# Order of gate, side work and heads in tiles 8 to 10, score banks, and the sigmoid of the LRU in a hybrid encoder block

### What is the reference?

```python
f = swiglu(rms_norm(h, g_ffn1_pre), w_ffn1_gate, w_ffn1_up, w_ffn1_down)      # D_FF = 2816
h = h + 0.5 * rms_norm(f, g_ffn1_post)
m = hybrid_mixer(rms_norm(h, g_mix_pre), ...)   # concat(y_lru, y_mla) @ w_out
h = h + rms_norm(m, g_mix_post)
f = swiglu(rms_norm(h, g_ffn2_pre), w_ffn2_gate, w_ffn2_up, w_ffn2_down)
h = h + 0.5 * rms_norm(f, g_ffn2_post)

def rg_lru(x, w_a, b_a, w_x, b_x, lam):         # x: after a causal convolution of width 4
    r = sigmoid(blockdiag(x, w_a) + b_a)
    i = sigmoid(blockdiag(x, w_x) + b_x)
    log_a = -8.0 * r * softplus(-lam)
    a = exp(log_a)
    mult = sqrt(-expm1(2.0 * log_a))
    u = mult * (i * x)
    # h[t] = a[t] * h[t-1] + u[t];  y_lru = h * gelu(gate)
```

### What does the change do?

In rounds 7 to 9 ScalarE does the gate of a slot, after the first half of the slot's exponentials, ahead of the side work, and the second half of them behind it. VectorE does the side work ahead of the heads' normalisation. In slots 0 to 21 of these rounds the scores use banks 3 and 4 alone; side matmuls near attention use banks 0, 1, 2 and 5. The attention of tiles 0 and 1 begins one slot earlier. The LRU's sigmoid, (1 + tanh(x/2)) / 2, is no longer written out by VectorE but folded into scale and bias of the functions that follow. The LRU of tile i begins at v = 25 for i < 5 and at v = 19 after that, instead of v = 18, and its steps are drawn together..

```diff
+LAST = 53
@@ attention_steps
-            slots = [(n, s) for s in (range(5, 14), range(5, 15), range(10, 19))[a]]
+            slots = [(n, s) for s in (range(4, 14), range(4, 15), range(10, 19))[a]]
@@ by_tanh
-    return n >= NT or n == NT - 1 and 5 <= s < 14
+    return n >= NT or n == NT - 1 and 4 <= s < 14
@@ pre_units
-    out += lru_units(i, v - 18)
+    out += lru_units(i, v - lru_start(i))
+def lru_start(i):
+    return 25 if i < NT - 3 else 19
@@ active
-    if 0 <= n - 2 < NT and SLOTS + s < TAIL:
+    if 0 <= n - 2 < NT and SLOTS + s < LAST:
@@ unit_order
-                banks, beside = (0, 1, 2), (3, 4, 5) if near else (3, 4, 5, 6, 7)
-                if n == NT + 1 and s >= 22:
-                    beside = banks
+                banks, beside = (0, 1, 2), (0, 1, 2, 5) if near else (3, 4, 5, 6, 7)
...
-                put_attention((3, 4, 5), a, t)
+                put_attention((3, 4) if n <= NT + 1 and s < 22 else (3, 4, 5), a, t)
@@ ScalarE, lru_step (called with v - lru_start(i) - 6 * c)
                         e.activation(out=RR[b], in_=bank(("br", i, c)), func=AF.Tanh, scale=0.5, bias=CL[:, 8 + c:9 + c])
                         e.activation(out=II[b], in_=bank(("bi", i, c)), func=AF.Tanh, scale=0.5, bias=CL[:, 12 + c:13 + c]).then_inc(s_th, 1)
+                        e.wait_ge(s_th, q + 1)
+                        e.activation(out=AA[b], in_=RR[b], func=AF.Tanh, scale=CL[:, c:c + 1], bias=CL[:, c:c + 1]).then_inc(s_ac, ac.tick())
+                        e.wait_ge(s_ac, ac.n)
+                        e.activation(out=RR[b], in_=RR[b], func=AF.Exp, scale=CL[:, 4 + c:5 + c], bias=CL[:, 4 + c:5 + c]).then_inc(s_ea, 1)
                     elif k == 8:
-                        e.wait_ge(s_sig, q + 1)
-                        e.activation(out=AA[b], in_=RR[b], func=AF.Tanh, scale=CL[:, 4 + c:5 + c]).then_inc(s_ac, ac.tick())
-                        e.wait_ge(s_ac, ac.n)
-                        e.activation(out=RR[b], in_=RR[b], func=AF.Exp, scale=CL[:, c:c + 1]).then_inc(s_ea, 1)
-                    elif k == 10:
                         e.wait_ge(s_em, q + 1)
                         e.activation(out=RR[b], in_=RR[b], func=AF.Ln, scale=-1.0).then_inc(s_ac, ac.tick())
                         e.wait_ge(s_ac, ac.n)
-                        e.activation(out=RR[b], in_=RR[b], func=AF.Exp, scale=0.5).then_inc(s_mu, 1)
+                        e.activation(out=RR[b], in_=RR[b], func=AF.Exp, scale=0.5, bias=LN_HALF[:, 0:1]).then_inc(s_mu, 1)
@@ ScalarE, rounds 7 to 15
-                        for i, v in active(n, s):
-                            first_part(i, v)
                         if s == 0 and n > NT:
                             down_out(n - 1, 7)
...
                                 e.activation(out=SG[J % 2], in_=bank(("g", n, s)), func=AF.Silu).then_inc(s_si, 1)
+                        for i, v in active(n, s):
+                            first_part(i, v)
+                        if s < 22:
                             probs(a, half, t1)
@@ VectorE, constants
-                    e.tensor_scalar(out=CL[:, 0:4], in0=P_, scalar1=-8.0, scalar2=None, op0=ALU.mult)
+                    e.tensor_scalar(out=CL[:, 0:4], in0=P_, scalar1=-2.0, scalar2=None, op0=ALU.mult)
@@ VectorE, lru_step
                     elif k == 7:
-                        e.wait_ge(s_th, q + 1)
-                        e.tensor_scalar(out=RR[b], in0=RR[b], scalar1=0.5, scalar2=0.5, op0=ALU.mult, op1=ALU.add)
-                        e.tensor_scalar(out=II[b], in0=II[b], scalar1=0.5, scalar2=0.5, op0=ALU.mult, op1=ALU.add).then_inc(s_sig, 1)
-                    elif k == 9:
                         e.wait_ge(s_ea, q + 1)
...
-                    elif k == 11:
-                        e.tensor_tensor(out=II[b], in0=II[b], in1=CV[b], op=ALU.mult).then_inc(s_vc, vc.tick())
+                    elif k == 9:
+                        e.scalar_tensor_tensor(out=II[b], in0=II[b], scalar=1.0, in1=CV[b], op0=ALU.add, op1=ALU.mult).then_inc(s_vc, vc.tick())
```

More of the change, by code:

```diff
@@ L420, in build @@
         GP = sb("GP", [128, 24], F32)
+        LN_HALF = sb("LN_HALF", [128, 1], F32)
         LT = sb("LT", [128, 24], F32)
@@ L586, in build @@
         s_cv = sem("s_cv")
-        s_sig = sem("s_sig")
         s_em = sem("s_em")
@@ L774, in early_attention @@
                         load_early_queries(a)
-                    if s == 3:
+                    if s == 2:
                         e.wait_ge(s_qr, 8 * (a + 6))
@@ L979, in first_part @@
                         e.dma_start(out=Vd[i, s, :, :], in_=VS[s % 2]).then_inc(d_vs[s % 2], 16)
-                    if v >= 29 and (v - 29) % 6 == 0 and (v - 29) // 6 < 4:
-                        c = (v - 29) // 6
+                    if (v - lru_start(i) - 9) % 6 == 0 and 0 <= (v - lru_start(i) - 9) // 6 < 4:
+                        c = (v - lru_start(i) - 9) // 6
                         e.wait_ge(s_yl, 4 * i + c + 1)
@@ L1467, in first_part @@
                     for c in range(4):
-                        lru_step(i, c, v - 18 - 6 * c)
+                        lru_step(i, c, v - lru_start(i) - 6 * c)
                 def lru_step(i, c, k):
@@ L1592, in constants @@
                     e.memset(HS[:], 0.0)
+                    e.memset(LN_HALF[:], math.log(0.5))
                     e.memset(HALO[:], 0.0)
```

### What did one profiled run look like?

One profiled execution on the slowest core, in us unless ns is written; L12 is line 12 of the kernel. 1 busy time (PEld: TensorE's weight loads), 2 busy tenths in 40 slices (PEclk: granted clock), 3 DMA queues, 4 the chain that ended last, 5 costly groups with the idle time before them and its releaser, 6 DMA issues.

```text
span 3156.2 us, 46738 instructions; the slowest of 8 cores (3138.4 to 3156.2 us)
## 1 busy us (share of the span) xinstructions
PE 2828.2 (90%) x12760; PEld 1280.4 (41%) x12760; DVE 1579.1 (50%) x2282; ACT 1808.1 (57%) x2964; POOL 281.1 (9%) x399
## 2 busy tenths in 40 slices
PE   7899898989999986976796789999999999999997
PEld 3344343434344432432342344444444444444443
DVE  4245656555546547555664535545435425424542
ACT  2245657575657563555453657467487487588321
POOL 1102021111102020020012010000000000000000
PEclk9999999999999997998898899999999999999999
DMA  9996757575656663552356154634624524523664
GB/s 174 227 242 168 210 162 207 159 202 148 194 155 194 174 175 83 189 166 86 120 160 184 69 143 146 202 118 133 215 80 136 179 76 132 164 69 103 200 212 147
DMA packets 187597, 497.36 MB, mean 158 GB/s; under 512 B 27480, under 2 KB 33368, under 8 KB 186124
## 3 DMA queue, kind: packets, MB, share of 16 engines
q1 hardware_dynamic: 165208, 411.42, 41.6%
q0 software_dynamic: 21568, 81.91, 12.6%
q10 hardware_dynamic: 576, 1.05, 0.1%
HBM read 446.15 MB, written 109.90 MB: 176 GB/s over the span
## 4 chain that ended last, share of the span: by engine, by line
PE 60%; DVE 13%; DMA 10%; ACT 8%; issue 7%; POOL 1%; DVEq 0%; ACTq 0%; SPq 0%; POOLq 0%
PE ps L1194 20%; PE ps L1209 16%; PE ps L1165 7%; PE ps L1174 6%; PE ps L1219 6%; DVE AR L1806 3%; PE ps L1284 3%; DMA AR<-gu1b 2%; DMA AR<-gu 2%; DVE AR L1660 2%; DMA AR<-dn 2%; DMA AR<-h 1%; DVE AR L1663 1%; PE ps L1138 1%; DVE AR L1858 1%
## 5 line engine op out<-in xcount | busy, mean ns | idle before, releaser
L1194 PE MATMUL ps<-AR 128*128 128x512 bf16 x5632 | 1395.8, 388 | 105.3 <-DVE AR L1858 38.7
L1194 PEld LDWEIGHTS ps<-AR 128*128 128x128 bf16 x5632 | 555.2, 100 | 784.4 <-issue 194.6
L1209 PE MATMUL ps<-AR 128*128 128x512 bf16 x2816 | 714.4, 380 | 6.2 <-DMA AR<-dn 5.4
L1396 ACT ACTIVATE AR<-ps 128x512 bf16<-128x512 f32 (+3 forms) x1152 | 624.4, 567 | 155.8 <-PE ps L1165 119.3
L1165 PE MATMUL ps<-AR 96*128 96x512 bf16 (+4 forms) x1152 | 426.8, 370 | 113.6 <-ACT AR L1396 104.6
L1174 PE MATMUL ps<-AR 128*96 128x512 bf16 (+3 forms) x1152 | 427.5, 371 | 5.4 <-DVE AR L1809 5.4
L1209 PEld LDWEIGHTS ps<-AR 128*128 128x128 bf16 x2816 | 274.6, 98 | 322.8 <-issue 16.1
L1858 DVE SCALAR_TENSOR_TENSOR AR<-AR,ps 128x512 f32<-128x512 f32 x185 | 127.0, 687 | 456.8 <-ACT AR L1556 455.6
L1806 DVE RECIPROCAL AR<-ps 32x512 f32<-32x512 f32 x64 | 214.6, 3353 | 182.0 <-PE ps L1174 180.6
L1830 DVE TENSOR_TENSOR AR<-AR,ps 128x512 bf16<-128x512 f32 x154 | 105.5, 686 | 329.6 <-ACT AR L1514 175.6
L1219 PE MATMUL ps<-AR 128*128 128x512 bf16 x896 | 214.7, 391 | 35.0 <-DVE AR L1746 30.0
(11 more groups left out here) (140 smaller groups left out, 2213.4 us busy)
## 6 DMA issues: line engine op xcount, KB each, us to landing
AR<-gu2b SPq DMA_DIRECT2D x176, 512.0 KB, 4.0
AR<-gu1b SPq DMA_DIRECT2D x132, 512.0 KB, 5.7
AR<-dn2b SPq DMA_DIRECT2D x128, 352.0 KB, 3.1
AR<-dn1b SPq DMA_DIRECT2D x112, 352.0 KB, 3.4
h<-AR SPq DMA_DIRECT2D x128, 256.0 KB, 4.1
AR<-h SPq DMA_DIRECT2D x128, 256.0 KB, 4.7
AR<-xT SPq DMA_DIRECT2D x116, 256.0 KB, 6.5
AR<-woutb SPq DMA_DIRECT2D x32, 512.0 KB, 4.8
```

The lines of the kernel that those rows point to most:

```text
L1194: ins = e.matmul(ps, lhsT=Wv[:, o:o + 128], rhs=XN[kc], start=kc == 0, stop=kc == 7)
L1209: ins = e.matmul(ps, lhsT=Wv[:, o:o + 128], rhs=HID[j], start=j == 0, stop=j == 21)
L1396: e.activation(out=pt(a, t)[:, qlo:T], in_=ps[:, qlo:T], func=AF.Exp, scale=SCALE).then_inc(s_p, 1)
```

### What were the times without the change?

| what | value |
| --- | --- |
| time, median of 3 runs | 3150.42 us (3144.94 to 3495.15) |
| profiled execution, its own time | 3158.83 us |
| profiled execution, span of the slowest core | 3156.2 us |
| spans of the 8 cores | 3138.4 to 3156.2 us |
| granted TensorE clock of the 8 cores | 0.961 to 0.965 |
| TensorE (PE) busy | 2828.2 us, 90% |
| ScalarE (ACT) busy | 1808.1 us, 57% |
| VectorE (DVE) busy | 1579.1 us, 50% |
| GpSimd (POOL) busy | 281.1 us, 9% |

### What did the forecast say?

TensorE bounds the kernel up to the seventh tile; in tiles 8 to 10 nothing is full and ScalarE and VectorE wait in turn. 59 less 14 plus 10 gives 55 us: 3150 to 3095 us, range 3045 to 3145.

### Did it help?

New time over old: 0.9841, so faster.

The changed kernel takes 0.9841 of the time before (95% interval 0.9813 to 0.987), and in a second comparison 0.9819 (0.9802 to 0.9836). Its executions lie between 3095.5 and 3101.3 us; the profiled one took 3100.32 us, with a span of 3098.5 us. Every number here leaves out the executions in which a die ran slow, and where a profile caught one, the four cores of that die: in three of the first four of the changed kernel the four cores of one die ran at a clock of 0.80 to 0.90, and the median of those four, 3369.93 us, is therefore not used.

A forecast was written before the change was run, and what follows sets the result against it.

The forecast's parts named there:

- A ring of two engines that wait in turn, and the change opens it: Tiles 8 to 10: ScalarE's side work waits 7.60 to 9.55 us for VectorE, VectorE for the queued gate; new orders end this.
- Half of the 118 us of waits comes back, less 14 for the missing bank, and 10 from the clock: Tiles 8 to 10: TensorE's waits for exponential, gate product and rotary products shrink by 59 us; net gain 55 us.
- The term of the clock: Stretches from 1200 and 1400 us: half of the 21 us that the low clock costs comes back, 10 us.
- The 14 us for the missing score bank: Tiles 8 to 10: two score banks instead of three, with half the exponentials behind side work, cost about 14 us.
- The LRU's later start moves work where TensorE is already full, so I count nothing: Tiles 1 to 5: the later start falls where TensorE already bounds the kernel, so it was counted as nothing.
- The folded sigmoid: Side work of tiles 8 to 10: without the sigmoid step, ScalarE's 9.35 us wait that it releases goes away.

### Why the prediction named nearly the right time and missed two of its terms

**What made the kernel faster.** In rounds 7 to 9 ScalarE and VectorE worked in order through lists that locked them in a ring: ScalarE's side work of a slot (LRU functions, squares of the mixer's norm) waited for VectorE's side work of the slot before, which stood behind a head's normalisation of 4.8 us (a 3.35 us reciprocal and two products); and VectorE's gate product waited for ScalarE's gate, which stood behind that side work. TensorE starved: 173.1 us idle of 793.8 on the slowest core, at a clock of 0.89. With the gate ahead of the side work and the heads behind it the rounds took 716.0 us. The cause is shown from both sides: with both orders put back in the changed kernel they took 794.3 us and the kernel 1.0055 of the time before, though all the rest of the change was in place; with the orders (and the split of the banks that goes with them) alone put into the kernel before it took 0.9754.

The Trainium skill (PSUM — Partial Sum Buffer, Engine vs sequencer instructions) says that "ScalarE/VectorE/GpSimdE queues are strict FIFO". The traces agree: before the change ScalarE stood 7.60 and 9.55 us at a square whose input VectorE had not written, while exponentials on finished scores were next in its list, and TensorE stood 4.93 and 5.48 us for those exponentials.

**"A ring of two engines that wait in turn, and the change opens it": right.** The rows that it named show ScalarE's half; VectorE's half is the 171.2 us that its gate products waited for ScalarE in rounds 7 to 9, 101.5 in the changed kernel. What the prediction did not see is that the ring has two links and that cutting the one on ScalarE is nearly enough. With VectorE's order alone put back the kernel took 3109.4 to 3115.4 us, with ScalarE's alone 3127.0 to 3130.0, with both 3181.8, against 3100.6 for the changed kernel. The kernel before itself took 3144.9 to 3169.7 us beside these runs, so the parts of the spans are the safer measure: rounds 7 to 9 took 722.0, 741.8 and 795.4 us against 716.2 (means over eight cores, over four for 741.8). The losses of 6 and 26 us do not add up to the 79 us of both.

**"Half of the 118 us of waits comes back, less 14 for the missing bank, and 10 from the clock": too small.** The forecast for rounds 7 to 9 was 55 us, measured are 77.8: 54.9 us of idle time where 45 were counted, and 22.9 us from the clock where 10 were. The term of the clock was the most mis-sized: it had been worked out for two stretches of 100 us, while the clock was low in parts of all three rounds (0.89 over 794 us). The wait for the exponential fell by over two thirds, from 81.2 to 25.3 us. The 14 us for the missing score bank stay unproved: in the changed kernel no wait stands out that would carry them, and three score banks with the new orders weren't tried. What took something back was not forecast: with the heads last, value matmuls wait 21.4 us for normalised heads instead of 5.4, and the loads of values (`AR<-Vd`) are waited for 14.9 us instead of 3.6.

The Trainium skill (TensorE: Matmul & The Clock Gate, HAM oscillation — how this bites in real kernels) describes a TensorE that falls back to the low one of its two clocks, 1.2 GHz, in the wait of each pass of a loop and pays for it in the matmuls behind. The trace of the kernel before agrees in kind: the mean clock was 0.83 in a stretch where TensorE was busy 68.4 of 100 us, and 0.98 where it was busy 187.2 of 200.

**"The LRU's later start moves work where TensorE is already full, so I count nothing": this step failed.** Up to round 6 the changed kernel lost 17.7 us on the slowest core, and 16.7 on the mean of the eight. With the start alone put back to v = 18 this part took 1073.4 us on the mean instead of 1085.4, so 12 us of the loss are the start's. It puts the LRU's last groups in front of the norm products on VectorE, and the wait of the mixer's projections for these products rose from 4.6 to 19.7 us; but their wait for the rotary products, 11.9 us, went at the same time, so that pair explains only some 3 us. Between the down projections of rounds 1 and 6 TensorE was idle 6 us more with the late start, and the same matmuls took 10 us longer, at a mean clock of 0.979 instead of 0.990; why the clock fell is open. In rounds 7 to 9 the late start gave 8 us back (716.2 us against 724.4), which was not counted either. So in the whole it costs little: 3092.2 to 3097.5 us with the start put back, 3095.5 to 3101.3 us without. By the ratios to the kernel before, 0.9777 against 0.9819 to 0.9841, it would be 13 to 20 us.

**The folded sigmoid** was said to remove a 9.35 us wait. The wait went, but no gain came of it. The kernel with the new orders and banks but without the fold, without the LRU's drawn-together steps and without the attention's extra slots took 3083.3 to 3090.9 us; with all of them and the same start it took 3092.2 to 3097.5. Rounds 7 to 9 were equal (724.0 and 724.4 us on the mean of the cores). The part before was 8.5 us longer with them (1073.4 against 1064.9), where two profiles of the same instructions lay 3.8 us apart. So they bring nothing that shows and probably cost a few us ahead of round 7; which of them does is open.

So 3095 us against some 3098 us is a near hit of the sum, by two errors of opposite sign: some 23 us too little gain in rounds 7 to 9, and a loss of 18 us in the rounds before that was taken as nothing. That the two nearly cancel is luck.

### What carries over to other kernels?

When no engine is full and two of them each wait for the other, look for the ring in their lists: which wait stands in front of work that another engine needs and that is ready. Try each cut alone; here the exchange of two calls on ScalarE alone brought 73 of the 79 us in rounds 7 to 9, the one on VectorE alone 54. And count a piece of work moved "into a full part" by what it stands in front of on its own engine, not by TensorE's load. When a wait has grown, look for the one that it replaced before you call it the loss.

### What did the runs show of the hardware?

The clock gave back more than expected: 2638 matmuls took 620.7 us at a mean granted clock of 0.89 and 597.8 us at 0.93, 29% of the gain of those rounds, without a change to one matmul.

The scatter between cores and profiles is larger than some of the effects: up to round 6, two kernels with the same instructions there took 1077.6 and 1069.4 us on their slowest cores and 1068.7 and 1064.9 us on the mean of eight; the changed kernel, profiled twice, took 1085.4 and 1086.3 us on the mean.
